# Running attention by itself, and preparing the next queries beside the finish stage, in a two-layer diffusion trunk

## The edit

The loop over latent blocks runs attention of block b alone; then query preparation of block b+1 alternates with the finish of block b, which also embeds the first part of the preparation (load, norm, transpose, pooling input) of block b+2. Fillers are put in at every step of that alternation and write W1. Query preparation uses W1 only and issues its four heads as one step. The finish gets W0 as a second wide PSUM tile: attention and pooling outputs go there, u and v of layer 1 are computed back to back into W2 and W0 with their two gelu chains side by side, and the layer-1 gate projection is issued before the layer norm of v. Several steps are merged. The prompts use the same finish.

```diff
-            QL = W0[:, 512:768]
+            QL = W1[:, 768:1024]
...
-                pe_mm(W0[:, mcol:mcol + 128], W_ukT[:, h, :], qnopeT[0][:], True, True,
-                      ["W_ukT", "qnopeT0"], ["W0b"])
+                pe_mm(W1[:, mcol:mcol + 128], W_ukT[:, h, :], qnopeT[0][:], True, True,
+                      ["W_ukT", "qnopeT0"], ["W1b"])
...
-                if h % 2 == 1:
-                    yield
+            yield
...
+            for h in range(4):
+                col = h * 256 + tb * 128
+                pe_mm(W0[:, h * 128:(h + 1) * 128], ol[:, col:col + 128], W_uv[:, h, :], True, True,
+                      [("olT", hb, h, tb), "W_uv"], ["W0a"])
+            yield
             v_copy("dve", dT[:], Mb[:, 0:512], ["Mb"], ["dT"])
-            yield
+            act(Xf0[:], W2[:], AF.Tanh, WK, [k0], scale=0.5)
+            yield
+            for g in range(4):
+                pe_mm(W0[:, 512 + g * 128: 512 + (g + 1) * 128], dT[:, g * 128:(g + 1) * 128],
+                      W_pool[:, g, :], True, True, ["dT", "W_pool"], ["W0b"])
             if embed is not None:
                 embed(tb, xf1)
-            act(Xf0[:], W2[:], AF.Tanh, WK, [k0], scale=0.5)
             yield
...
-            yield from gelu2(WK, Xf0, k0)
             yield
             for nb in range(2):
-                hT_mm(W2[:, nb * 512:(nb + 1) * 512], ["W2" + "ab"[nb]], lambda k: mT[:, k, :], mk, W_inc,
+                hT_mm(W0[:, nb * 512:(nb + 1) * 512], ["W0" + "ab"[nb]], lambda k: mT[:, k, :], mk, W_inc,
                       "W_inc", 1024 + nb * 512, 1024 + (nb + 1) * 512)
-            yield from gelu2(WK, Xf1, k1)
-            yield
...
+            act(Xf0[:], W2[:], AF.Square, WK, [k0], scale=sq)
+            act(Xf1[:], W0[:], AF.Square, VK, [k1], scale=sq)
+            yield
+            v_stt("dve", Xf0[:], Xf0[:], 1.0, W2[:], ALU.add, ALU.mult, [k0] + WK, [k0])
+            v_stt("dve", Xf1[:], Xf1[:], 1.0, W0[:], ALU.add, ALU.mult, [k1] + VK, [k1])
+            yield
+            act(Xf0[:], Xf0[:], AF.Tanh, [k0], [k0], scale=C1)
+            act(Xf1[:], Xf1[:], AF.Tanh, [k1], [k1], scale=C1)
+            yield
+            v_stt("dve", Xf0[:], Xf0[:], 1.0, W2[:], ALU.add, ALU.mult, [k0] + WK, [k0])
+            yield
             for nb in range(2):
                 hT_mm(W2[:, nb * 512:(nb + 1) * 512], ["W2" + "ab"[nb]], lambda k: mT[:, k, :], mk, W_inc,
                       "W_inc", 2048 + nb * 512, 2048 + (nb + 1) * 512)
+            v_stt("dve", Xf1[:], Xf1[:], 1.0, W0[:], ALU.add, ALU.mult, [k1] + VK, [k1])
...
-                pe_mm(W0[:, 0:512], ident[:], W_in[:, 0, 0:512], True, True, ["ident", "W_in"], ["W0a"])
+                pe_mm(W1[:, 0:512], ident[:], W_in[:, 0, 0:512], True, True, ["ident", "W_in"], ["W1a"])
...
-                if fill and not alive[0]:
+                if fill and (fill_always or not alive[0]):
                     filler_mm(fill)
...
         run(gen_prep(qs, 0))
-        run(gen_attn(qs, 0))
         if nblk > 1:
-            run(gen_prep(qs, 1))
-        for b in range(1, nblk):
-            if b + 1 < nblk:
-                emb = lambda tb, xb, b=b: prepA_tile(qs, b + 1, tb, xb=xb, u_bank=(Mb[:, 0:512], "Mb"))
-                front = chain(gen_attn(qs, b), gen_prepQ(qs, b + 1))
-            else:
-                emb = None
-                front = gen_attn(qs, b)
-            run(interleave([front, gen_finish(qs, b - 1, emb)], [1, 1], fill=FILL))
-        run(interleave([iter(()), gen_finish(qs, nblk - 1)], [1, 1], fill=FILL))
+            prepA_tile(qs, 1, 0)
+            prepA_tile(qs, 1, 1)
+        for b in range(nblk):
+            run(gen_attn(qs, b))
+            emb = None
+            if b + 2 < nblk:
+                emb = lambda tb, xb, b=b: prepA_tile(qs, b + 2, tb, xb=xb, u_bank=(Mb[:, 0:512], "Mb"))
+            side = gen_prepQ(qs, b + 1) if b + 1 < nblk else iter(())
+            run(interleave([side, gen_finish(qs, b, emb)], [1, 1], fill=FILL, fill_always=True))
```

More of the change, by code:

```diff
@@ L554, in gen_prepQ_tile @@
                 yield
-            QL = W0[:, 512:768]
-            hT_mm(QL, ["W0b"], lhs, lkeys, W_in, "W_in", QL0, QL0 + 256)
+            QL = W1[:, 768:1024]
+            hT_mm(QL, ["W1b"], lhs, lkeys, W_in, "W_in", QL0, QL0 + 256)
             ms_ap, ms_key = statcol()
-            act(qn[:], QL, AF.Square, ["W0b"], ["qn", ms_key], scale=1.0 / 16.0, accum=ms_ap)
+            act(qn[:], QL, AF.Square, ["W1b"], ["qn", ms_key], scale=1.0 / 16.0, accum=ms_ap)
             r_ap, r_key = rstd_from(ms_ap, ms_key, EPS)
-            act(qn[:], QL, AF.Identity, ["W0b", r_key], ["qn"], scale=r_ap)
+            act(qn[:], QL, AF.Identity, ["W1b", r_key], ["qn"], scale=r_ap)
             yield
@@ L591, in gen_prepQ_tile @@
                 mcol = 768 + (h % 2) * 128
-                pe_mm(W0[:, mcol:mcol + 128], W_ukT[:, h, :], qnopeT[0][:], True, True,
-                      ["W_ukT", "qnopeT0"], ["W0b"])
-                act(qabsT[:, col:col + 128], W0[:, mcol:mcol + 128], AF.Identity, ["W0b"],
+                pe_mm(W1[:, mcol:mcol + 128], W_ukT[:, h, :], qnopeT[0][:], True, True,
+                      ["W_ukT", "qnopeT0"], ["W1b"])
+                act(qabsT[:, col:col + 128], W1[:, mcol:mcol + 128], AF.Identity, ["W1b"],
                     [("qabsT", h, tb)])
@@ L673, in gen_attn @@
                 yield
-        def gelu2(wkeys, Xf, kx):
-            act(Xf[:], W2[:], AF.Square, wkeys, [kx], scale=math.sqrt(C2))
-            yield
-            v_stt("dve", Xf[:], Xf[:], 1.0, W2[:], ALU.add, ALU.mult, [kx] + wkeys, [kx])
-            yield
[L680 to L683, removed]
         def gen_finish_tile(q, b, tb, embed=None):
@@ L698, in gen_finish_tile @@
             WK = ["W2a", "W2b"]
+            VK = ["W0a", "W0b"]
             dma("ldX%d" % xa, "sp", Xa[:], xrows(q, i), [], [ka])
@@ L721, in gen_finish_tile @@
             yield
[L722 to L729, removed]
+            v_stt("dve", TB[:], W0[:], 0.5, Xf0[:], ALU.mult, ALU.mult, VK + [k0], ["TB"])
             yield
@@ L756, in gen_finish_tile @@
                       "W_inc", nb * 512, (nb + 1) * 512)
-            yield from gelu2(WK, Xf0, k0)
+            yield
+            for nb in range(2):
+                hT_mm(W0[:, nb * 512:(nb + 1) * 512], ["W0" + "ab"[nb]], lambda k: mT[:, k, :], mk, W_inc,
+                      "W_inc", 1024 + nb * 512, 1024 + (nb + 1) * 512)
+            yield
+            sq = math.sqrt(C2)
+            act(Xf0[:], W2[:], AF.Square, WK, [k0], scale=sq)
[8 more added lines that the diff above has]
+            v_stt("dve", Xf0[:], Xf0[:], 1.0, W2[:], ALU.add, ALU.mult, [k0] + WK, [k0])
             yield
@@ L760, in gen_finish_tile @@
                 hT_mm(W2[:, nb * 512:(nb + 1) * 512], ["W2" + "ab"[nb]], lambda k: mT[:, k, :], mk, W_inc,
-                      "W_inc", 1024 + nb * 512, 1024 + (nb + 1) * 512)
-            yield from gelu2(WK, Xf1, k1)
+                      "W_inc", 2048 + nb * 512, 2048 + (nb + 1) * 512)
+            v_stt("dve", Xf1[:], Xf1[:], 1.0, W0[:], ALU.add, ALU.mult, [k1] + VK, [k1])
             yield
             tk.op("dve", lambda: nc.vector.bn_stats(bnst[:, 0, :], Xf1[:, 0:512]), [k1], ["bnst0"])
-            yield
             tk.op("dve", lambda: nc.vector.bn_stats(bnst[:, 1, :], Xf1[:, 512:1024]), [k1], ["bnst1"])
@@ L782, in gen_finish_tile @@
             for g in range(4):
-                pe_mm(W2[:, g * 256:(g + 1) * 256], W_sT[:, g, :], TB[:, g * 256:(g + 1) * 256], True, True,
-                      ["W_sT", "TB"], ["W2" + "ab"[g // 2]])
+                pe_mm(W0[:, g * 256:(g + 1) * 256], W_sT[:, g, :], TB[:, g * 256:(g + 1) * 256], True, True,
+                      ["W_sT", "TB"], ["W0" + "ab"[g // 2]])
+            act(Xf1[:], W2[:], AF.Tanh, WK, [k1], scale=0.5)
+            yield
             for g in range(4):
-                v_stt("dve", Xf0[:, g * 256:(g + 1) * 256], W2[:, g * 256:(g + 1) * 256], bsc[:, g:g + 1],
+                v_stt("dve", Xf0[:, g * 256:(g + 1) * 256], W0[:, g * 256:(g + 1) * 256], bsc[:, g:g + 1],
                       Xf0[:, g * 256:(g + 1) * 256], ALU.add, ALU.mult,
-                      ["W2" + "ab"[g // 2], "bsc", k0], [k0])
-                yield
-            for nb in range(2):
-                hT_mm(W2[:, nb * 512:(nb + 1) * 512], ["W2" + "ab"[nb]], lambda k: mT[:, k, :], mk, W_inc,
-                      "W_inc", 2048 + nb * 512, 2048 + (nb + 1) * 512)
-            act(Xf1[:], W2[:], AF.Tanh, WK, [k1], scale=0.5)
+                      ["W0" + "ab"[g // 2], "bsc", k0], [k0])
             yield
@@ L824, in filler_mm, with interleave @@
             for _ in range(n):
-                pe_mm(W0[:, 0:512], ident[:], W_in[:, 0, 0:512], True, True, ["ident", "W_in"], ["W0a"])
-        def interleave(gens, weights=None, fill=0):
+                pe_mm(W1[:, 0:512], ident[:], W_in[:, 0, 0:512], True, True, ["ident", "W_in"], ["W1a"])
```

(1 more changed line is left out.)

## The computation

```python
def trunk(x, cond, layer_p, even_p, odd_p, cache_ckv, cache_kpe):
    for l in range(DEPTH):                       # DEPTH = 2
        shift, scale, gate = jnp.split(jax.nn.silu(cond) @ w_ada[l] + b_ada[l], 3, axis=-1)
        h = rmsnorm(x, norm_pre[l]) * (1 + scale) + shift
        out = mixer_ap(h, ...) if l % 2 == 0 else mixer_c(h, ...)
        x = x + gate * rmsnorm(out, norm_post[l])

def mixer_ap(h, ...):
    q_lat, kv_lat, k_pe, gate_a, pool_in, gate_b = jnp.split(h @ w_in, SPLITS_AB, axis=-1)
    q = rmsnorm(q_lat, q_norm) @ w_uq            # q_pe rotated; keys: ckv (own and cached), k_pe
    o_a = mla_attend(q_nope, q_pe, k_nope, keys_pe, v)
    o_b = multiscale_pool(pool_in, w_pool, pool_scale)
    return jnp.concatenate([o_a * silu(gate_a), o_b * silu(gate_b)], -1) @ w_out

def mixer_c(h, ...):
    u, v, gate = jnp.split(h @ w_in, 3, axis=-1)
    u, v = gelu(u), layernorm(gelu(v), ln_g, ln_b)
    sv = einsum('gpq,bnqgc->bnpgc', w_s, v in chunks of 128) + b_s
    return (u * sv * silu(gate)) @ w_out
```

## Where the time went without the edit

| what | value |
|---|---|
| time, median of 2 runs | 5044.41 us (5001.0 to 5087.83) |
| profiled execution, its own time | 5001.36 us |
| its span on the slowest core | 5000.3 us |
| busy: TensorE matmul, VectorE, ScalarE, GpSimd | 67%, 35%, 23%, 7% |
| chain that ended last: TensorE, VectorE, issue, DMA, ScalarE, GpSimd | 48%, 21%, 10%, 9%, 6%, 4% |
| granted TensorE clock, mean of this core | 0.790 |

### Its profile

The page is one execution under the profiler, slowest core; times in us unless marked ns, Lnnn a source line. Parts: engine busy times, 40 slices in busy tenths (PEclk is TensorE's granted clock), DMA queues, the critical chain, the costliest instruction groups (busy, mean ns, idle before and its releaser), DMA issues.

```text
span 5000.3 us, 54406 instructions; the slowest of 8 cores (4979.9 to 5000.3 us)
## 1 busy us (share of the span) xinstructions
PE 3365.6 (67%) x17253; PEld 1638.1 (33%) x17558; DVE 1733.4 (35%) x4054; ACT 1158.7 (23%) x2118; POOL 349.3 (7%) x908
## 2 busy tenths in 40 slices
PE   6143586676766767667676776767768766575757
PEld 6133432333333333333233333333333333232323
DVE  0144303333333333333333333333333333333333
ACT  0000032232322323233232322323223111111111
POOL 1111100000000000000000000000000000101010
PEclk9955557787877878778787887878778977787979
DMA  8423200000000000000000000000000000000000
GB/s 182 98 72 90 65 10 10 14 26 14 14 14 14 26 14 14 14 14 23 17 14 14 14 18 18 18 14 14 14 19 13 18 27 9 27 9 27 9 27 13
DMA packets 51171, 135.37 MB, mean 27 GB/s; under 512 B 7248, under 2 KB 16208, under 8 KB 50896
## 3 DMA queue, kind: packets, MB, share of 16 engines
q1 hardware_dynamic: 38448, 93.98, 6.1%
q0 software_dynamic: 12448, 37.89, 3.1%
HBM read 126.21 MB, written 21.76 MB: 30 GB/s over the span
## 4 chain that ended last, share of the span: by engine, by line
PE 48%; DVE 21%; issue 10%; DMA 9%; ACT 6%; POOL 4%; DVEq 1%; SPq 0%; ACTq 0%; POOLq 0%
PE ps_W L233 35%; PE ps_Tp L238 6%; PE ps_W L231 5%; DVE sb_X L266 5%; DMA sb_X<-xs 3%; DVE sb_TB L396 3%; POOL sb_stat L263 3%; DVE sb_X L263 2%; PE ps_Mb L233 2%; DVE sb_TB L257 2%; DMA ys<-sb_X 2%; ACT sb_PT L246 2%; DVE sb_TB L266 2%; DVE sb_hT L259 2%; DMA sb_W_in<-w_in_ap 1%
## 5 line engine op out<-in xcount | busy, mean ns | idle before, releaser
L246 ACT ACTIVATE sb_PT<-ps_W 128x512 bf16<-128x512 f32 x1104 | 646.9, 596 | 774.9 <-PE ps_W L233 754.9
L266 DVE SCALAR_TENSOR_TENSOR sb_X<-sb_X,ps_W 128x1024 f32<-128x1024 f32 x240 | 293.2, 1221 | 935.8 <-ACT sb_X L246 565.5
L238 PE MATMUL ps_Tp<-sb_ident,sb_TB 128*128 128x128 bf16 x1600 | 170.3, 271 | 641.3 <-DVE sb_TB L257 559.8
L233 PE MATMUL ps_W<-sb_W_inc,sb_mT 128*128 128x512 bf16 x1875 | 537.8, 447 | 24.9 <-DVE sb_X L266 20.1
L231 PE MATMUL ps_W<-sb_ckv_aug,sb_PT 128*128 128x129 bf16 x4416 | 471.3, 234 | 99.1 <-ACT sb_PT L246 87.9
L233 PE MATMUL ps_W<-sb_qpeT,sb_kpeT 64*128 64x512 bf16 x1104 | 461.1, 418 | 27.7 <-DVE sb_mT L259 10.1
L233 PE MATMUL ps_W<-sb_W_in,sb_ident 128*128 128x512 bf16 x1784 | 456.7, 406 | 4.5 <-issue 2.4
L231 PEld LDWEIGHTS ps_W<-sb_ckv_aug,sb_PT 128*128 128x128 bf16 x4416 | 298.5, 103 | 355.8 <-issue 327.8
L233 PE MATMUL ps_W<-sb_qabsT,sb_ckvT 128*128 128x512 bf16 x969 | 399.3, 412 | 0.0
L246 ACT ACTIVATE sb_X<-ps_W 128x1024 f32<-128x1024 f32 x160 | 163.6, 1023 | 849.1 <-PE ps_W L233 562.1
L238 PEld LDWEIGHTS ps_Tp<-sb_ident,sb_TB 128*128 128x128 bf16 x1600 | 129.4, 121 | 705.1 <-issue 705.1
(11 more groups left out here) (111 smaller groups left out, 3041.9 us busy)
## 6 DMA issues: line engine op xcount, KB each, us to landing
sb_X<-xs SPq DMA_DIRECT2D x96, 512.0 KB, 3.6
ys<-sb_X POOLq DMA_DIRECT2D x32, 512.0 KB, 3.0
sb_X<-w_ada SPq DMA_DIRECT2D x24, 512.0 KB, 5.2
sb_olT<-w_ada SPq DMA_DIRECT2D x48, 256.0 KB, 4.3
sb_X<-xp SPq DMA_DIRECT2D x24, 512.0 KB, 3.6
sb_W_inc<-w_in_c POOLq DMA_DIRECT2D x8, 768.0 KB, 6.7
sb_ropeT<-rope_tab SPq DMA_DIRECT2D x64, 64.0 KB, 2.4
yp<-sb_X POOLq DMA_DIRECT2D x8, 512.0 KB, 3.1
```

The costliest lines, as they stand in the source:

```text
L233: return tk.op("pe", lambda: nc.tensor.matmul(out, lhsT, rhs, start=start, stop=stop), reads, writes)
L238: return tk.op("pe", lambda: nc.tensor.transpose(out, in_, idn[:]), reads, writes)
L246: return tk.op("act", lambda: nc.scalar.activation(out=out, in_=in_, func=func, scale=scale, **kw), reads, writes)
L266: return tk.op(e, lambda: veng(e).scalar_tensor_tensor(out=out, in0=in0, scalar=scalar, in1=in1, op0=op0, op1=op1), reads, writes)
```

## A guess before measuring

No engine is full in the latent blocks; a long dependent chain, partly hidden by attention's matmuls, sets the time. 5001 + 714 (blocks) - 60 (ends) - 80 (prompts) = 5575 us; stated 5560, range 5230 to 5830.

## On the chip

Change in run time: +11.5%.

The changed kernel is slower: its time is 1.115 times that of the kernel before, with a 95% interval of 1.109 to 1.121. It took 5601 to 5613 us and the kernel before 5001 to 5026 us, so the loss is about 590 us. Slower was the forecast direction, and the time lies in the stated range of 5230 to 5830 us. In eight of its fourteen executions, the profiled one (5760 us) among them, one die or both had a lower granted clock, and both kernels' times here leave such executions out (the median of all eleven timed ones of the changed kernel is 5705 us).

A forecast was written before the change was run, and what follows sets the result against it.

The forecast's parts named there:

- the overlap of attention with the finish stage of the block before: Latent blocks: attention's matmuls no longer fill the finish stage's waits; a block takes 260 us, where it took 209.
- by way of the clock: Attention alone: clock enters high, falls in the gap between head pairs; first pair about 35 us, second 57, together 92.
- Finish and query preparation: Latent block after attention: two finish tiles 130 us, query preparation 24, embedded load, norm and transposes about 14; 168 us.
- The saving of the rewritten finish: Finish tile: side-by-side gelu chains, hoisted gate projection and own PSUM for attention output save about 10 us, 74.6 to 65.
- the eight prompt tiles: Prompts, where nothing overlapped before: the shorter finish gives back 8 x 10 = 80 us.
- The sum: Whole kernel: 5001 + 714 for about 14 blocks - 60 at the ends - 80 in the prompts = 5575 us.
- the ends: Ends of the latent loop: about 60 us saved, as one query preparation and the serial finish are shorter.
- The rival that did not come: Latent blocks: clock 1.00 in both pairs, query preparation hidden; block 220 us, kernel about 5020; within 2% had chance 0.08.

## Review

### Why the prediction was right

**The main cause.** The forecast was that the kernel loses the overlap of attention with the finish stage of the block before, and so it did. With the order of the latent blocks changed alone, the finish and the PSUM use as they were, the kernel took 6117 us in place of about 5010: some 1100 us, of which the rest of the change gives back 515. Before, a block took 209 us, in which attention's matmuls filled the waits of the finish, a chain of VectorE, ScalarE and GpSimd steps with short bursts of matmuls. Afterwards VectorE stood idle for 1376 us in all until a head pair's attention ended, in place of 138, and a block took 259 us, with the same VectorE work in it.

**Some 320 us of the net loss of 590 came by way of the clock.** The forecast was that attention alone would run its first head pair at high clock and its second at 0.50, after the gap of small transposes: 35 and 57 us. The pairs took 36 us at 1.00 and 56 us at 0.50. With twelve filler matmuls in that gap, the second pair ran at 1.00 and took 36 us, and the kernel took 5278 us, 324 less. At full clock in both pairs the loss against the kernel before is still 5%, though the finish is faster by then. So the clock makes the loss larger, by over half of it here, and is not its root: beside the finish, in the kernel before, the clock over such a stretch was 0.88. The Trainium skill, "TensorE: Matmul & The Clock Gate", section "HAM oscillation — how this bites in real kernels", tells the same pattern, gaps of TensorE after which the next stretch of work starts at half clock; the trace agrees for the gap (1.00 or 0.81 before it, 0.50 after it).

**Finish and query preparation.** They were put at 168 us of a block, made of two tiles of 65, 24 for query preparation and 14 for the embedded load and norm. Measured were 166.5 us, both without fillers and with the fillers in the gap between the pairs. In this sum two errors cancel: a tile takes 62.2 us and not 65, as read in the prompts, so that by subtraction 42 us, not 38, are left for the preparation and the embedded part. That split is an estimate, since the two were not measured by themselves.

**The saving of the rewritten finish was put a little too low.** It was put at 10 us of a tile (74.6 to 65 us). With the new finish in the prompts alone, a tile took 62.2 us, so it saved 12.4 us. Over the eight prompt tiles the forecast was 80 us; core 1 saved 96, and the whole kernel took about 85 us less. That a tile of the changed kernel's own profile took 66 us goes with the lower clock of that execution.

**The sum holds, in part by luck.** The forecast was 51 us more for each of 14 blocks, 714 in all, less 60 at the ends and 80 in the prompts: 574 us more. Core 1 of the changed kernel without fillers in the latent blocks took 5579 us, 579 more than core 1 before. Of these, 661 us are in the 14 blocks, 47 us each, because a block before took 211 us on average and not the 209 of the one that was read, and 258 afterwards, not 260. The prompts gave back 96. That leaves the ends, which cost some 13 us and did not save 60. The forecast counted one query preparation and the last finish as shorter, and left out that the first block, 157 us before with no finish beside it, now has a finish of its own and takes 258. Three terms were thus off by 53, 73 and 16 us, and the errors cancel to about 5. The stated 5560 us lies 15 below the forecast's own sum of 5575, for which it gives no reason. The measured 5602 us are of the slowest core; in the run without fillers the slowest cores were 20 to 40 us behind core 1, and on them the first pair of the first attention took 50 us at a clock of 0.52, in place of 31.

**The rival that did not come.** The kernel would have ended near 5020 us with full clock in both pairs and query preparation hidden in the finish, at 70 + 150 = 220 us a block. With the clock given back by fillers, a block took 239 us: 73 for the pairs and 166 for the finish with query preparation, which did not hide.

**The fillers were not the cause.** There were 4140 in place of 1784, 725 us more of TensorE time. Without any in the latent blocks the kernel took 5616 us, no less than the 5601 to 5613 of the changed kernel. The stretch of the finish took the same 166 us at a mean clock of 0.67 as it did with fillers at 0.85.

### What to carry to other kernels

If one stage is all TensorE and its neighbour is a chain of dependent steps on the other engines, the gain from running them side by side can be far larger than what a shorter chain returns: here 1100 us against 515. A rewrite that needs the PSUM banks of the overlapped stage should be charged for the overlap that it ends. Where stages must run one after the other, look at the granted clock on both sides of each gap; a dozen matmuls in each of 16 gaps of about 4 us were worth 324 us here.

### What the runs showed of the hardware

Attention by itself kept the clock that it had soon after its start. At 0.50 it held TensorE busy for 51.3 of 52 us and the clock did not rise; at 1.00 it stayed there for all of the 36 us of a pair. This held on all eight cores. Over the six profiles there are 1056 head pairs that ran alone in latent blocks. From 4 us after a pair's first exponential to its last, 427 were at 0.50 throughout, 628 were never below 0.81, and a single one, in the first attention of one core, rose from 0.50 to 1.00, in its first 6 us.

The fillers in the gap did raise it. In the first attention of that run, on core 1, the first pair had ended at 0.50. Twelve matmuls of 128x512 with the transposes among them filled the time from 718.7 to 724.3 us, and the clock was 0.96 in the 17.5 us from 722.5 on and then 1.00. The Trainium skill, "TensorE: Matmul & The Clock Gate", section "What's actually happening", has activity release the throttle. The stretch of 52 us at 0.50 with TensorE busy 99% of it does not fit that as it stands; why the clock rose beside the fillers and not in the attention was not tried.
